# A hybrid decoder layer: the normalised input of three groups turned by a transposing DMA in place of TensorE

### What does this kernel compute?

```python
def layer(x, conv_state, ret_state, pos0, norm1_g, w_in, ...):
    h = rmsnorm(x, norm1_g)                      # h1
    proj = h @ w_in                              # 1024 -> 3584
    q, k, v, g, bg, cg, xt = split(proj)         # 7 blocks of 512 columns
    o = groupnorm(retention(rotary(q), rotary(k), v)) * silu(g)
    u = cg * xt
    y = bg * conv3(u)
    x = x + concat(o, y) @ w_out
    h2 = rmsnorm(x, norm2_g)
    return x + (silu(h2 @ w_gate) * (h2 @ w_up)) @ w_down    # d_ff 2816
```

### What does the change do?

h1 of groups 1 to 3 (the second to the fourth) is turned by a transposing DMA from `hb0` to `h1T`, issued by SyncE after `hb0` is written; step P does nothing for them. A semaphore `h1_in` counts the arrivals, and whoever waited for the turn waits for it. The first group and the sample stay as they were.

```diff
@@ _count
-        elif st == "P":
+        elif st == "P" and g in (0, 4):
             tp["x", T[k]] = len(tp)
@@ new helper
+        def h1_in_place(e, t):
+
+            if ("x", t) in TP:
+                turned_out(e, ("x", t))
+            else:
+                e.wait_ge(h1_in, 16 * (XO[t] - 4))
@@ TensorE
-                if stage == "P":
+                if stage == "P" and g in (0, 4):
                     pe.wait_ge(hb0_done, XO[T[k]] + 1)
                     turn(("x", T[k]), 8, lambda a: hb0[:, a * 128:(a + 1) * 128])
...
-                    turned_out(pe, ("x", t))
+                    h1_in_place(pe, t)
...
-                    turned_out(pe, ("x", T[-1]))
+                    h1_in_place(pe, T[-1])
@@ ScalarE
-                elif stage == "P":
+                elif stage == "P" and g in (0, 4):
                     t = T[k]
                     turned(act, ("x", t))
                     act.activation(out=h1(g)[:, :, cols(t)], in_=pT[:, :, :], func=AF.Copy).then_inc(pt_free, 1)
@@ VectorE, step Y
-                    if i:
+                    if 0 < i < 6:
                         turned(dve, ("x", BY_X[i - 1]))
+                    elif i:
+                        h1_in_place(dve, BY_X[i - 1])
@@ SyncE
                 if stage == "Y":
                     i = XO[T[k]]
+                    if 2 <= g < 4:
+                        filled(sp, last_conv(g - 2))
                     sp.wait_ge(hb0_done, i + 1)
+                    if 0 < g < 4:
+                        sp.dma_start_transpose(out=h1(g)[:, :, cols(T[k])], in_=hb0[:, :]).then_inc(h1_in, 16)
                     if i < 2 or 5 <= i < NT - 2:
                         load_x(i + 5 if i < 2 else i + 2)
...
                     elif g == 2:
-                        turned_out(sp, ("x", BY_X[-1]))
+                        h1_in_place(sp, BY_X[-1])
```

More of the change, by code:

```diff
@@ L365, in build_program @@
         h2T_in = [sem("h2T_in%d" % i) for i in range(5)]
-        sc_in = sem("sc_in")
+        sc_in, h1_in = sem("sc_in"), sem("h1_in")
         x2_out = [sem("x2_out%d" % i) for i in range(2)]
```

### What did one profiled run look like?

One profiled execution on the slowest core, in us unless ns is written; L12 is line 12 of the kernel. 1 busy time (PEld: TensorE's weight loads), 2 busy tenths in 40 slices (PEclk: granted clock), 3 DMA queues, 4 the chain that ended last, 5 costly groups with the idle time before them and its releaser, 6 DMA issues.

```text
span 891.6 us, 13856 instructions; the slowest of 8 cores (882.6 to 891.6 us)
## 1 busy us (share of the span) xinstructions
PE 818.9 (92%) x4546; PEld 425.2 (48%) x4604; DVE 372.5 (42%) x699; ACT 224.4 (25%) x446; POOL 178.7 (20%) x286
## 2 busy tenths in 40 slices
PE   0699869999999999999999999799999999999996
PEld 0345435554555554444455555344444455465552
DVE  1442764785688557724132233212331232322323
ACT  2245234433453234212101110011121121111211
POOL 1741134443452255300011010000100000100001
PEclk9999979999999999999999999899999999999999
DMA  9999302752461777995889799830130030120301
GB/s 218 239 181 173 59 25 76 227 170 73 128 192 61 119 161 166 190 197 142 177 193 184 188 207 159 233 113 2 47 142 1 24 142 1 52 92 1 142 1 71
DMA packets 94680, 110.70 MB, mean 124 GB/s; under 512 B 21842, under 2 KB 76498, under 8 KB 94612
## 3 DMA queue, kind: packets, MB, share of 16 engines
q1 hardware_dynamic: 51780, 69.70, 26.0%
q0 software_dynamic: 37936, 26.74, 22.7%
q10 hardware_dynamic: 4896, 13.37, 4.1%
HBM read 96.36 MB, written 35.72 MB: 148 GB/s over the span
## 4 chain that ended last, share of the span: by engine, by line
PE 78%; DMA 10%; DVE 6%; issue 3%; ACT 1%; POOL 1%; SPq 0%; DVEq 0%; ACTq 0%; POOLq 0%
PE pb L454 56%; PE pb L614 17%; DMA x_s<-xr 3%; DMA w_in<-w_in 2%; DMA xr<-x 2%; PE pT L471 2%; DMA xin<-x 2%; PE pb L568 2%; DMA xr<-x_s 1%; DVE oT L768 1%; DVE rm L814 1%; DVE Ccp L777 1%; DVE u L850 0%; ACT junk L627 0%; DVE ra L812 0%
## 5 line engine op out<-in xcount | busy, mean ns | idle before, releaser
L454 PE MATMUL pb<-h2T,gu 128*128 128x384 bf16 (+1 forms) x1760 | 325.8, 347 | 0.4 <-DVE xr L917 0.4
L454 PEld LDWEIGHTS pb<-h2T,gu 128*128 128x128 bf16 x1760 | 172.1, 98 | 152.6 <-issue 0.9
L931 DVE TENSOR_TENSOR aT<-pb,sgg 128x384 bf16<-128x384 f32 (+1 forms) x110 | 67.2, 611 | 233.3 <-PE pb L454 231.5
L731 ACT ACTIVATE sgg<-pb 128x384 bf16<-128x384 f32 (+1 forms) x110 | 58.6, 533 | 329.1 <-PE pb L454 329.1
L454 PE MATMUL pb<-h1T,w_in 128*128 128x512 bf16 x496 | 116.8, 382 | 0.8
L614 PE MATMUL pb<-wdnB,aT 128*128 128x512 bf16 x464 | 102.1, 379 | 0.6
L981 POOL TENSOR_SCALAR ms<-ss 128x1 f32<-128x1 f32 x51 | 13.4, 263 | 420.0 <-ACT junk L627 418.8
L454 PE MATMUL pb<-w_in,h1T 128*128 128x512 bf16 x371 | 91.9, 396 | 4.9 <-DMA w_in<-w_in 3.3
L938 DVE TENSOR_TENSOR xr<-pb,xr 128x512 f32<-128x512 f32 x68 | 46.8, 691 | 115.6 <-PE pb L614 104.1
L454 PEld LDWEIGHTS pb<-h1T,w_in 128*128 128x128 bf16 x512 | 48.8, 98 | 52.8 <-issue 1.4
L614 PEld LDWEIGHTS pb<-wdnB,aT 128*128 128x128 bf16 x476 | 46.6, 98 | 55.8
(11 more groups left out here) (101 smaller groups left out, 657.9 us busy)
## 6 DMA issues: line engine op xcount, KB each, us to landing
xr<-x_s SPq DMA_DIRECT2D x34, 512.0 KB, 6.2
xr<-x SPq DMA_DIRECT2D x19, 512.0 KB, 5.6
x_s<-xr ACTq DMA_DIRECT2D x17, 512.0 KB, 6.6
x_s<-xr SPq DMA_DIRECT2D x17, 512.0 KB, 5.1
y<-xr SPq DMA_DIRECT2D x17, 512.0 KB, 2.7
xin<-x SPq DMA_DIRECT2D x14, 512.0 KB, 4.5
w_in<-w_in POOLq DMA_DIRECT2D x7, 1024.0 KB, 32.9
gu<-w_gate POOLq DMA_DIRECT2D x11, 512.0 KB, 9.7
```

The costliest lines, as they stand in the source:

```text
L454: ins = pe.matmul(bk[:, 0:N], lhsT=lhsT, rhs=rhs, start=(i == 0), stop=(i == len(chunks) - 1))
L731: act.activation(out=sgg[n % 2][:, 0:N], in_=bk[:, 0:N], func=AF.Silu).then_inc(free_sem(("f", g, fc, 0)), 1)
L931: dve.tensor_tensor(out=aT[:, a_slot(g, fc), 0:N], in0=bk[:, 0:N], in1=sgg[FO[g, fc] % 2][:, 0:N], op=ALU.mult).then_inc(free_sem(("f", g, ...
```

### What were the times without the change?

| | before |
|---|---|
| median of 3 runs | 892.77 us (891.84 to 1039.41) |
| profiled execution | 893.32 us |
| its span, slowest core | 891.6 us (all cores 882.6 to 891.6) |
| TensorE matmul busy | 818.9 us, 92% |
| VectorE busy | 372.5 us, 42% |
| ScalarE busy | 224.4 us, 25% |
| GpSimd busy | 178.7 us, 20% |
| TensorE busy, 140 to 180 us / 220 to 260 us | 38.78 us / 39.02 us |
| share of the DMA engines, 50 to 100 us / 100 to 140 us | 1.01 / 0.09 |
| granted clock, 50 to 100 us / 113 to 125 us / 140 to 180 us | 0.99 / 0.64 / 1.00 |

### Did it help?

The edit saved 0.62% of the run time.

| | before | after |
|---|---|---|
| median | 892.77 us | 886.49 us (885.53 to 888.83, 5 runs) |
| ratio to before | | 0.9938, 95% interval 0.9917 to 0.9959 |
| profiled execution | 893.32 us | 886.34 us |
| span, slowest core | 891.6 us (core 0) | 884.6 us (core 1) |
| ScalarE busy | 224.4 us | 213.8 us |

By the medians the change saves 6.3 us, by the ratio 5.5 us. On another chip, measured later, the ratio was 0.9904 (0.9873 to 0.9936), which is 8.6 us of 897.66 us. Three slow executions, 1039.41 and 1026.35 us of the kernel before and 996.25 us of one experiment, are left out of the ratios.

The account below looks back on a forecast made before the run. TensorE, busy 92% of the span, was taken to set the pace. From 892.8 us, 6 us for turns and 3 us for the pT queue came off, about 884 us, range 878 to 891 us.

Parts of the forecast that it names:

- The sum: Whole kernel: 892.8 us less 6 us for turns off TensorE and 3 us for the pT queue, about 884 us.
- A turn costs TensorE 0.45 us, and eleven of them 5 us: TensorE, groups two to four: next matmul starts 0.45 us after a turn; eleven are 5 us, with the 1.01 us one 6 us.
- The queue for pT: TensorE's turns no longer wait for PSUM tile pT; a projection step fits the 7.92 us wait at 121.44 us; 3 us saved.
- The wait of 2.11 us near 77 us: TensorE's wait at 77.31 us goes, but the next wait for VectorE, near 99 us, probably takes it back.
- the twelve copies free nothing on the path: Twelve copies out of PSUM leave ScalarE, which is 25% busy; nothing on the path is freed.
- VectorE's wait for the single buffer `hb0` should not show: Mixing stage: tiles over 10 us apart, transfers land after 4.9 us, 11 us at worst, so VectorE's wait stays hidden.
- The other half of the step: TensorE's wait for h1T should not show, since tiles are read some 30 us after they are made.
- The way to the other side: Before 103 us, weight loads make three transfers land 10 us late, delaying VectorE and TensorE up to 20 us; about 905 us.
- whatever the mixing stage saves reaches the end: TensorE sets the mixing stage's pace, and the half behind it is TensorE's alone, so savings there reach the end.

### Why was the prediction right, and which step of it was not?

The forecast was 884 us in a range of 878 to 891 us; 886.49 us was measured. The main cause of the outcome: TensorE sets the pace, and twelve turns and the waits around the shared PSUM tile left it. From the first pS matmul (the scores) after 50 us to the first h2T matmul of the feed-forward, the median core needed 7.5 us less, in each of two pairs of profiles (312.3 to 304.7 us, 313.2 to 305.8 us); 5.5 us of it lie behind the first w_out matmul near 146 us (222.7 to 217.2 us, in both pairs). Some 4 to 7 us more that the change could have brought were held back ahead of that matmul by VectorE's wait for the late landing of three transfers: with that wait alone taken away, by two buffers for the second group's tiles, the way to the first h2T matmul was 299.4 us, and the kernel stood at 0.9861 of the kernel before, in place of 0.9938 (and 0.9904 on another chip).

That the number came out so close is in part luck. The sum had 9 us of gain and no loss. Without VectorE's wait the gain up to the first h2T matmul was 12.9 to 13.8 us, 4 to 5 us more than the sum had; the wait, put at nothing, took 5 to 6 us of it. The two misses cancelled.

- **A turn costs TensorE 0.45 us, and eleven of them 5 us: in line with the trace.** Seven lie behind the first w_out matmul: 7 x 0.45 = 3.2 us of the 5.5 us. TensorE's busy time there fell by 3.4 us on one core (212.73 to 209.34 us).
- **The queue for pT, 3 us: right in kind and about in size.** The wait of 7.92 us became one of 6.05 us, with a projection step ahead of it. From the end of that wait to the first w_out matmul it was 3.2 us less in one pair of profiles (25.2 to 22.0 us) and 3.7 us in the other (25.8 to 22.1 us); this holds the step that moved and the turn that went, for which the prediction had about 4 us. The wait of 2.11 us near 77 us went too, and was taken back by new waits, as foreseen, though by others than were named.
- **That the twelve copies free nothing on the path: wrong, by up to 1.4 us.** Behind the first w_out matmul TensorE had waited twice, 0.71 us each, until ScalarE had copied the turned q and k out of pT. In the timeline of core 1 before, q and k were turned from 151.75 us, but ScalarE, which copied h1 for 1.02 us from 150.28 us and had two more steps behind it, came to their copy only at 153.61 us; after the change neither wait is left. No run separates the copies from the turns here. A wait of 1.9 us for a normalised tile, which the sum had not counted, went as well, and 1.3 us of other waits came. With the turns this makes 5.2 us, where the stretch lost 5.5 us.
- **That VectorE's wait for the single buffer `hb0` should not show: the step that failed.** It was read from the landing of the h2 transfers, 4.9 us in the middle and 11 us at worst, which were issued from 292 us on. The first three new ones run beside the weight loads, and landed after 14.2, 13.9 and 10.3 us. The tiles were 14.5 and 14.2 us apart before, so after the landing and the issue two of three made VectorE wait, 17.2 us in all, and what TensorE needs next (ST, the masked scores) stood behind. The way from the first pS matmul to the end of the wait near 121 us became 2.0 us longer (63.8 to 65.8 us; 0.7 us in the second pair); with two buffers it was 60.2 us. The other half of the step held: TensorE never waited for an h1T transfer, on any core of both profiles.
- **The way to the other side was this very mechanism, put at up to 20 us.** It is real, but cost about 6 us: over half of VectorE's standing there had been idle time before (4.37 and 5.13 us of waiting for GpSimd), and the rest is partly hidden behind TensorE's own work.
- The second group alone by DMA, with its wait, took 895.49 us beside 895.62 us of the kernel before: 0.9 to 1.8 us were saved up to the first h2T matmul, and not in the end. The third and fourth groups alone gave 0.9957 (0.9943 to 0.9970), and 4.5 to 5.4 us up to that matmul.
- That whatever the mixing stage saves reaches the end holds only roughly: 7.5 us were saved ahead of the first h2T matmul, 6.3 us in the medians of the first pair and 8.6 us by the ratio of the second. The feed-forward part, which the change does not touch, took 518.2 to 523.7 us in seven profiles of five kernels. It was equal in the second pair of profiles (520.8 and 521.1 us), but 2.7 us longer after the change in the first. Whether the change ever costs time there stays open with two pairs.

### What carries over to other kernels?

Do not price a new DMA by the same kind of transfer in a quieter stretch: 3.1 us became 14.2 us here. The landings of other transfers in the right stretch are not enough either: the x loads there took about 8 us before the change. When a turn moves from TensorE to a DMA, its source buffer is held until the landing, and not for the 0.6 us of the turn; give it a second buffer where the queues are full, since the engine that refills it works in order and holds back other work. And when work leaves a shared PSUM tile, count the waits of its other users as well as the work itself.

### What did the runs show of the hardware?

A transposing DMA of 256 KB is many small packets. Queue 1 went from 51780 packets to

```profile
q1 hardware_dynamic: 64452, 72.85, 29.9%
```

that is 12672 more for twelve tiles, 1056 each, about 248 bytes apiece; the weight loads beside them move about 1 KB in a packet (566 packets, 0.57 MB). The x load behind the first of them on the same queue took 14.7 us; before the change the x loads between 58 and 76 us took 7.9 to 8.8 us in the median of a core. The Trainium skill says on its page "DMA: Bandwidth & Descriptors", in the section "Queues, rings and completion order", that a DMA engine with several queues to serve takes them in turn, a packet at a time. The trace agrees with that rule: a transfer of many small packets lands late beside a queue that is always full (14.2 us), and early alone (3.1 us). That the size of the packets is the reason, and not the load alone, no run here shows.

The feed-forward part of the kernel before took 518.2 us in one profile and 520.8 us in another, by core 517.3 to 524.6 us. Part of the difference arises at one step near 395 us, where TensorE waits until VectorE has the last x rows from a DMA. On core 1 of the kernel before, the w_out step of 16 matmuls behind that wait took

```profile
399.53 3.61 PE L454 MATMUL pb<-w_out,oT 128*128 128x512 bf16 x16 [1.95 <-DVE xr L917]
```

at a granted clock of 1.00, and on core 1 after the change

```profile
394.05 6.53 PE L461 MATMUL pb<-w_out,oT 128*128 128x512 bf16 x16 [4.04 <-DVE xr L926]
```

at a granted clock of 0.53, so mostly at the lower of the two clocks, 1.2 in place of 2.4 GHz. The lower clock shows at this step on one core of eight in the first profile of the kernel before and on five in the second, on six in both profiles of the changed kernel, and on all eight with the second group alone by DMA, the kernel with the longest feed-forward part.
